# A two-layer diffusion backbone: the expert phase's row table built by matrix products, its overflow loop in threes, and the scan's first inversion level on VectorE

### What does this kernel compute?

```
def step(S, inp):
    r_t, w_t, k_t, v_t, a_t, b_t = inp
    sa = jnp.einsum('bhvk,bhk->bhv', S, a_t)
    S = S * w_t[:, :, None, :] + sa[..., None] * b_t[:, :, None, :] + v_t[..., None] * k_t[:, :, None, :]
    y = jnp.einsum('bhvk,bhk->bhv', S, r_t) if emit else None
    return S, y
```

```
row_tok = jnp.full((n_rows,), n_tok, jnp.int32).at[dest].set((order // TOP_K).astype(jnp.int32))
def expert_block(args):
    rows, e = args
    xb = t_pad[rows]
    h = jax.nn.silu(xb @ w1[e]) * (xb @ w3[e])
    return h @ w2[e]
```

### What was edited?

There are three edits.

1. Expert phase, table. The DRAM table, its clearing, the scatters and the load of 128 numbers for each block are taken out. VectorE splits each row number into a block number q and a place m within the block (four instructions for all tokens), and then makes, for each tile of tokens and each choice, two matrices: a 128 x 128 one that is 1 where the column is m, and a 128 x 56 one that holds the token number where the column is q. PE adds up their products in one PSUM bank: 20 products in layer 0, 16 in layer 1. VectorE copies the sum, a table of 128 places x 56 blocks, to SBUF as integers (`idx`), and each gather takes its column of it. The one-hot matrices lie in buffers (`xg`, `yo`) that aren't needed yet. SyncE loads two constants for it. The work on the order of experts (L2328 to L2335) moves ahead of the work on their room, so that `ids_done` comes before `nov_done`.
2. Expert phase, overflow loop: 9 passes of three blocks each in place of 27 passes of one; a pass is skipped when its first block isn't used.
3. Scan phase. Level 0 is no longer on PE: VectorE turns G's half by 32 x 32 blocks, masks it and adds the identity (`first_level`), which gives `T` after level 0; `begin_t` puts that T into the PSUM banks, and levels 1 to 5 go on as before. `read_out(1)` comes directly after `update(1)` on PE, `take_out(1)` ahead of the levels on ScalarE, `advance(1)` after the turns of level 0 on VectorE. SyncE loads a small identity for both halves, two more DMAs at the start of the phase.

The core of the diff:

```diff
-OVER = max(most_over(layer) for layer in range(DEPTH))
+TRIO = 3
+OVER = -(-max(most_over(layer) for layer in range(DEPTH)) // TRIO) * TRIO
...
+                for z in range(NZ):
+                    sp.dma_start(eye2[half[z]], ins["k_ident"][0:C, 0:C]).then_inc(c_in, 16)
...
+                    def first_level(j):
+                        dve.wait_ge(g_done, i * 4 + (2 * j + 2))
+                        for z in range(NZ):
+                            dve.transpose(Ym[half[z], j], G[par][half[z], j, z, :, C:P])
+                        dve.drain()
+                        dve.tensor_tensor(Ym[:, j], Ym[:, j], levels[:, 0, :].unsqueeze(1).broadcast_to([P, CH, C]),
+                                          ALU.mult)
+                        dve.drain()
+                        dve.tensor_tensor(T[:, j], Ym[:, j], eye2[:].unsqueeze(1).broadcast_to([P, CH, C]), ALU.add
+                                          ).then_inc(t1_done, 1)
...
                         take_g(0)
+                        first_level(0)
                         take_g(1)
-                    if behind and not ahead:
+                        first_level(1)
+                        for j in range(PAIR):
+                            turn_t(0, j)
+                    if behind:
                         advance(1)
-                    for l in range(LEVELS if ahead else 0):
+                    for l in range(1, LEVELS if ahead else 0):
...
                         if j == 0:
                             pe.wait_ge(g_done, k * 4)
-                            pe.sem_inc(pe_step, 1)
+                        pe.wait_ge(t1_done, i * PAIR + (j + 1))
+                        pe.sem_inc(pe_step, 1)
                         for z in range(NZ):
-                            pe.matmul(bank(2 + j)[half[z]], eye(z), eye(z).unsqueeze(1).broadcast_to([C, CH, C]),
-                                      start=True, stop=True)
+                            pe.matmul(bank(2 + j)[half[z]], eye(z), T[half[z], j], start=True, stop=True)
...
                     if behind:
                         update(1)
+                        read_out(1)
                     if ahead:
                         for j in range(PAIR):
                             begin_t(j)
-                    for l in range(LEVELS if ahead else 0):
+                    for l in range(1, LEVELS if ahead else 0):
                         for j in range(PAIR):
                             up(l, j)
-                        if l == 0 and behind:
-                            read_out(1)
...
-            with eng.Fori(0, OVER) as i:
-                with eng.If(i < used):
-                    block(i)
+            with eng.Fori(0, OVER // TRIO) as g:
+                with eng.If(g * TRIO < used):
+                    for j in range(TRIO):
+                        block(g * TRIO + j)
...
-                pool.wait_ge(rows_done, 1)
-                for t in range(t0, NT):
-                    for j in range(2):
-                        pool.indirect_dma_start(net.table, bass.IndirectOffsetOnAxis(net.row[:, t, j:j + 1], 0),
-                                                token[:, t:t + 1], None).then_inc(scattered, 16)
-                pool.wait_ge(scattered, 16 * 2 * n)
+                pool.wait_ge(table_done, 1)
                 for k, (row0, _, _, _) in enumerate(blocks):
...
-                    pool.dma_start(idx[b][:], net.table[ds(row0, P), :]).then_inc(idx_in[b], 16)
-                    pool.wait_ge(idx_in[b], m * 16)
-                    pool.sem_inc(pool_step, 1)
-                    pool.indirect_dma_start(xg[b][:], None, net.f, bass.IndirectOffsetOnAxis(idx[b][:, 0:1], 0)
+                    pool.indirect_dma_start(xg[b][:], None, net.f,
+                                            bass.IndirectOffsetOnAxis(idx[:, row0 // P:row0 // P + 1], 0)
...
+                dve.tensor_scalar(place_q[:, T], rowf[:, T], 1.0 / P, -(P - 1) / (2.0 * P), ALU.mult, ALU.add)
+                dve.drain()
+                dve.tensor_scalar(place_q[:, T], place_q[:, T], ROUND, None, ALU.add)
+                dve.drain()
+                dve.tensor_scalar(place_q[:, T], place_q[:, T], ROUND, None, ALU.subtract)
+                dve.drain()
+                dve.scalar_tensor_tensor(place_m[:, T], place_q[:, T], float(-P), rowf[:, T], ALU.mult, ALU.add)
+                dve.drain()
+                dve.wait_ge(t_in, 32)
+                for t in range(t0, NT):
+                    for j in range(2):
+                        i = 2 * (t - t0) + j
+                        dve.tensor_scalar(in_block(i), iota[:], place_m[:, t, j:j + 1], None, ALU.is_equal)
+                        dve.tensor_scalar(of_block(i), iota[:, 0:NB], place_q[:, t, j:j + 1], token[:, t:t + 1],
+                                          ALU.is_equal, ALU.mult)
+                        dve.drain()
+                        dve.sem_inc(hot_done, 1)
...
-                dve.sem_inc(rows_done, 1)
+
+                dve.wait_ge(table_ps, 1)
+                dve.tensor_copy(idx[:], ps[:, 7, 0:NB])
+                dve.drain()
+                dve.sem_inc(table_done, 1)
...
-                pe.wait_ge(rows_done, 1)
+                for i in range(2 * n):
+                    pe.wait_ge(hot_done, i + 1)
+                    mm = pe.matmul(ps[:, 7, 0:NB], in_block(i), of_block(i), start=(i == 0), stop=(i == 2 * n - 1))
+                mm.then_inc(table_ps, 1)
```

More of the change, by code:

```diff
@@ L1457, in step @@
                         take_u(1)
-                    for l in range(TOP if ahead else 0):
+                        take_out(1)
+                    for l in range(1, TOP if ahead else 0):
                         for j in range(PAIR):
                             take_t(l, j)
-                        if l == 1 and behind:
-                            take_out(1)
-                    if behind and not ahead:
-                        take_out(1)
                 steps(act, step)
@@ L1620, in up @@
                                 mm = pe.matmul(bank(j)[half[z], h, :], G[par][half[z], j, z, h, C:P],
-                                               T[half[z], j, h, :] if l > 0 else eye(z), start=True, stop=True)
+                                               T[half[z], j, h, :], start=True, stop=True)
                         mm.then_inc(y_ps, 1)
                     def grow(l, j):
-                        pe.wait_ge(ym_done, i * (LEVELS * PAIR) + (at_step(l, j) + 1))
-                        if l > 0:
-                            pe.wait_ge(tt_done, i * (TOP * PAIR) + (at_step(l - 1, j) + 1))
+                        pe.wait_ge(ym_done, i * (TOP * PAIR) + (at_step(l, j) + 1))
+                        pe.wait_ge(tt_done, i * (TOP * PAIR) + (at_step(l, j) + 1))
                         pe.sem_inc(pe_step, 1)
@@ L1633, in grow @@
                                 if l < TOP:
-                                    mm = pe.matmul(o, TT[half[z], j, h, :] if l > 0 else eye(z), y, start=False,
-                                                   stop=True, skip_group_check=True)
+                                    mm = pe.matmul(o, TT[half[z], j, h, :], y, start=False, stop=True,
+                                                   skip_group_check=True)
                                 else:
@@ L2104, in expert_phase @@
         w2 = [sb(f"w2{b}", [P, HF, D]) for b in range(3)]
-        idx = [sb(f"idx{b}", [P, 1], I32) for b in range(NX)]
         xg = [sb(f"xg{b}", [P, D]) for b in range(NX)]
@@ L2122, in expert_phase @@
         w1_free, w3_free, w2_free = sem("w1_free"), sem("w3_free"), sem("w2_free")
-        idx_in = [sem(f"idx_in{b}") for b in range(NX)]
         x_in = [sem(f"x_in{b}") for b in range(NX)]
@@ L2303, in _ @@
                 dve.drain()
+                one = grid[0:1]
+                dve.tensor_tensor(one, rank[0:1, :].unsqueeze(1).broadcast_to([1, NE, NE]),
+                                  pos_row[:].unsqueeze(2).broadcast_to([1, NE, NE]), ALU.is_equal)
+                dve.drain()
+                dve.tensor_tensor(one, one, e_row[0:1, :].unsqueeze(1).broadcast_to([1, NE, NE]), ALU.mult)
+                dve.drain()
+                dve.tensor_reduce(blk[:, OVER + 1:], one, AX.X, ALU.add)
+                dve.drain()
+                dve.tensor_copy(net.blocks[:, OVER + 1:], blk[:, OVER + 1:])
+                dve.drain()
+                dve.sem_inc(ids_done, 1)
                 dve.tensor_scalar(tmp[:], rank[:], float(nT + nD + nS), 64.0, ALU.min, ALU.mult)
@@ L2391, in extra @@
                 def extra(i):
+                    dve.tensor_copy(ov_row[:], idx[:, ds(i + K, 1)])
+                    dve.drain()
+                    dve.sem_inc(ov_idx, 1)
                     turn_x(i + K)
```

88 lines of the change are left out of this document (42 added, 46 removed).

### What did one profiled run look like?

How to read it: one execution, slowest core, us unless ns; L and a number is a source line. 1 busy time by engine, 2 the same in 40 slices (tenths; PEclk the granted TensorE clock), 3 DMA queues, 4 the chain that set the end, 5 groups by cost and what they waited for, 6 DMA issues and landing times. The chain is left out here.

```text
span 5470.5 us, 98507 instructions
## 1 busy us (share of the span) xinstructions
PE 4422.4 (81%) x40362; PEld 2616.4 (48%) x40362; DVE 2266.9 (41%) x3271; ACT 1204.2 (22%) x1958; POOL 654.9 (12%) x598
## 2 busy tenths in 40 slices
PE   5798958978988673999936988698888868399991
PEld 0343525657887341444413444365778754144440
DVE  1265426745554571111132654376455538211114
ACT  0121116732222000100101221276222211001011
POOL 0132310000000322000010333100000013100001
PEclk7898968989999886999977999799999989699995
DMA  8566451022221525899945565301222233589994
GB/s 370 185 165 201 140 203 31 22 60 73 58 61 38 180 96 160 328 379 396 391 177 196 164 199 153 105 24 33 73 67 63 57 109 129 172 329 382 410 385 142
DMA packets 256977, 944.71 MB, mean 173 GB/s; under 512 B 41276, under 2 KB 103996, under 8 KB 229976
## 3 DMA queue, kind: packets, MB, share of 16 engines
q1 hardware_dynamic: 197304, 767.01, 38.9%
q0 software_dynamic: 24656, 87.09, 6.0%
q10 hardware_dynamic: 34640, 84.96, 4.1%
HBM read 730.16 MB, written 169.52 MB: 164 GB/s over the span
## 5 line engine op out<-in xcount | busy, mean ns | idle before, releaser
L755 PE MATMUL ps<-w,hT 128*128 128x480 f32 (+1 forms) x2240 | 909.7, 566 | 23.9 <-DMA hT<-s_hT 22.6
L2429 PE MATMUL ps<-w,xT 128*128 128x512 f32 (+1 forms) x2272 | 795.1, 596 | 7.5 <-DVE xT L2376 7.5
L755 PEld LDWEIGHTS ps<-w,hT 128*128 128x128 f32 x2240 | 435.6, 197 | 475.1 <-issue 424.9
L2429 PEld LDWEIGHTS ps<-w,xT 128*128 128x128 f32 (+1 forms) x2272 | 313.1, 168 | 442.4 <-issue 431.9
L2381 DVE TENSOR_TENSOR sg<-sg,ps 128x512 f32<-128x512 f32 x56 | 38.5, 688 | 1087.8 <-ACT sg L2245 1087.8
L2429 PE MATMUL ps<-w,hT 128*128 128x512 f32 (+1 forms) x1136 | 394.8, 594 | 3.3 <-ACT hT L2236 3.3
L1074 DVE TENSOR_REDUCE nm<-ps 128x1 f32<-128x1280 f32 (+1 forms) x216 | 295.8, 1370 | 179.6 <-PE ps L1165 179.5
L1165 PE MATMUL ps<-KT,qs 32*128 32x512 f32 (+3 forms) x1200 | 288.0, 598 | 97.1 <-DMA KT<-s_qkT 72.9
L2027 PE MATMUL ps<-w,yT 128*128 128x512 f32 x576 | 274.8, 639 | 22.3 <-DVE xg L1918 17.5
L1032 ACT ACTIVATE work<-ps,nm 128x1280 f32<-128x1280 f32 (+1 forms) x216 | 265.9, 1231 | 118.1 <-DVE nm L1074 113.9
L2429 PEld LDWEIGHTS ps<-w,hT 128*128 128x128 f32 (+1 forms) x1136 | 154.8, 168 | 203.8 <-issue 198.5
(11 more groups left out here) (281 smaller groups left out, 5759.0 us busy)
## 6 DMA issues: line engine op xcount, KB each, us to landing
w<-in_e_w SPq DMA_DIRECT2D x192, 2048.0 KB, 16.2
wt<-in_w_mod SPq DMA_DIRECT2D x16, 3072.0 KB, 24.6
s_ye<-yo ACTq DMA_DIRECT2D x56, 512.0 KB, 11.5
w<-in_w_in ACTq DMA_DIRECT2D x12, 1920.0 KB, 17.8
ra<-s_scan SPq DMA_DIRECT2D x160, 128.0 KB, 2.8
kb<-s_scan SPq DMA_DIRECT2D x160, 128.0 KB, 2.8
x<-s_x SPq DMA_DIRECT2D x36, 512.0 KB, 4.8
pf<-po SPq DMA_DIRECT2D x20, 840.0 KB, 5.3
```

Of the source, the lines that this page charges most:

```text
L755: mm = pe.matmul(ps[:, c, 0:n], hT[i % 2][:, t, :], w[:, c, t, 0:n], start=(t == 0), stop=(t == DT - 1))
L2429: mm = pe.matmul(ps[j * m:(j + 1) * m, bank, :], xs[:, t, j * m:(j + 1) * m], w[:, t, cols], start=(t == 0), stop=(t == nt - 1), skip_grou ...
```

### How fast was the old version?

| | |
|---|---|
| median of 3 runs | 5462.58 us (5460.55 to 5465.83) |
| profiled execution, its own time | 5472.22 us |
| its span | 5470.5 us |
| PE, VectorE, ScalarE, GpSimd busy | 81%, 41%, 22%, 12% |
| mean granted TensorE clock | 0.896 of full speed |
| scan phases | 1146.2 to 1778.6 us, 3817.5 to 4452.3 us |
| expert phases | 2039.2 to 2804.6 us, 4664.9 to 5376.2 us |

### What happened to the run time?

Change in run time: -2.5%.

The changed kernel takes 5328.6 us (median of 4 runs, 5316.7 to 5337.1) against 5464.2 (4 runs): ratio 0.975, 95% interval 0.9728 to 0.9771, 135.6 us faster, 18 more than the 117.2 of the forecast. The profiled execution is its fastest, 5316.7 with a span of 5314.7.

The account below looks back on a forecast made before the run. Phases run serially behind barriers, bounded by PE's wait for the first gather, overflow passes and the scan chain. Savings 37.9 + 28.8 + 19.2 + 31.3 = 117.2 us off 5472.2 give 5355.0, as a median 5345; range 5300 to 5385.

Parts of the forecast that it names:

- Table: Experts, row numbers to PE's first transposition: 30.2 us for 68.1 in layer 0, saving 37.9; layer 1 saves 28.8.
- The pair: Experts' table, two one-hot matrices on VectorE: 0.6 us a pair, bounds 0.4 and 0.9; 20 pairs, 12.0 us.
- the gather behind the weights: Experts, first gather to PE: 12.6 us while weights stream, rather than 4.5 on quiet queues.
- Overflow loop: End of the experts: 9 skipped passes for 27, ScalarE ending last at 0.44 and 0.55 us each; 19.2 us saved.
- Rival 3: Overflow loop: each pass fetches code twice at 3.39 us, losing 37 us per layer; 24 us faster, 5439; chance 0.05.
- Scan: Scan phase: 46 us gained over 20 steps, less 1.7 for loads and 13 for the clock: 31.3 us saved.
- the first level: Scan, level 0 moved to VectorE: PE's sum of level 1 starts 2.3 us sooner a step, 46 us over 20 steps.
- rival 4: Scan: half-height transposition costs four times 0.71 us; 170 us more, 53 us lost overall, 5515; chance 0.03.
- The clock, -13: Scan, PE's new 2 us idle between begin_t's halves: clock falls in a third of steps, 2 us each, 13 lost.
- Rival 2: Scan: the clock falls in every step, costing 40 us instead of 13; 90 us faster overall, 5372; chance 0.15.
- The move of `read_out(1)`: Scan: some 2 us of PE work moved behind update(1), where PE has nothing else to do; effect nothing.
- rival 1: Gather takes the quiet 4.5 us and new scan idle doesn't lower the clock: 146 us faster, 5316; chance 0.19.

Follow-up runs that it names:

- experiment 7: The changed kernel with SyncE waiting for the first gathered block before issuing weights beyond expert 0's first loads: 5308.3 us, 0.9717 of the kernel before.
- experiment 5: The changed kernel with four more 64x512 products on PE per step, filling the idle between the halves of begin_t: 5320.5 us, 0.9739 of the kernel before.
- experiments 3 and 4: 3: changed kernel, read_out(1) left between the first level's halves, 5399.5 us (0.9879); 4: that kernel, its products also run unused behind update(1), 5368.6 us (0.9821).

### Why was the prediction right, and where it was not?

- **Table: right.** The chain is 29.6 and 26.6 us, forecast 30.2 and 27.8; saved 38.5 and 30.0, forecast 37.9 and 28.8. The pair (0.63 for 0.6), the overflow arithmetic on the path and the gather behind the weights (11.7 and 11.3 for 12.6) came as worked out, and experiment 7 shows why the gather took the slow value. By times alone the table gave 59.4 (51 to 68 by the interval) of 66.7.
- **Overflow loop: right in its mechanism.** Nine passes of 0.45 and 0.61 us on ScalarE, forecast 0.44 and 0.55. Alone it gave 13.3 us (7 to 20) of 19.2. Rival 3 had a wait of 3.39 us twice in every pass: one branch of such a length came, on PE in layer 1, hidden behind ScalarE. Of the rule in the Trainium skill ("Runtime: NRT & Kernel Launch", "Instruction fetch mechanics"), that a taken branch to code outside the fetched window waits for it, the traces show at most single long branches, 3.7 to 4.0 us, in layer 1 in threes and in both layers with 27; not one in each pass.
- **Scan: the term that failed.** Forecast 31.3, measured 65.1 alone (59 to 77) and 57.1 between the two profiles. Of its working, the first level is 3.0 us a step (3.3 over the whole step), not 2.3: 60 to 66 us instead of 46. VectorE's consecutive instructions overlap: two turns take 1.30 us where one takes 0.71, and the state's first instruction starts before they end. From the last mask of G (ends 1639.47) to the sum it is 6.30 us, where the forecast had 6.8, and that mask ends 0.6 late, not 0.8. The half-height transpositions are 1.43 for two, as forecast, so rival 4 falls.
- **The clock, -13: nearly right, by a guess.** The idle between the halves of `begin_t` is there (1.83 us for the forecast's 2) and brings the clock down in 2 and 5 of 18 steps at some 3 us each, where the forecast had a third of the steps at 2 us; it gave no row for the third (experiment 5). Rival 2, a fall in every step, didn't come. With 60 to 66 us for the level, less the forecast's 1.7 for the loads, which no run shows by itself, and 6 to 15 for the clock the scan comes to 43 to 58: the profiles' 57.1 lies at its upper end, the runs' 65 above it, and what is left isn't located.
- **The move of `read_out(1)`, costed at nothing.** That is what it costs, since PE had nothing else to do there, and the sum has the move in it. What the forecast didn't see is that the scan's gain hangs on it: it is worth 7 us by itself and 72 to 77 with level 0 on VectorE. Left empty, the same idle time lowers the clock, and the product comes to stand on the path. By the ratios of experiments 3 and 4, 0.9879 - 0.9821 of before, 32 us, is the clock, and 0.9821 - 0.9748, 40 us, goes with the product's place on the path (and that of `take_out(1)` on ScalarE), of which the stretch to the sum shows 1.6 us in each of 18 steps, 28. Without the move rival 2's mechanism is there, at another place than it named.
- **The sum was nearer than its parts, which is partly luck**: a scan 26 to 34 us too small, table and loop 13 too large by the single runs (by the two profiles' phases they are 86.0 for the forecast's 85.9). The time, 5328.6, lies in the range 5300 to 5385, between the forecast and rival 1's 5316; of rival 1's two open points the one about the clock came in part, the quiet gather didn't until experiment 7 made it.

### What carries over to other kernels?

When work leaves PE for another engine, price what PE does in the time that it leaves empty: here the level moved without independent products in that gap gained nothing, the products moved without the level gained 7 us, both together 65, and even products that nobody uses paid. Where two engines' chains end together, shorten both or neither. A small transfer on which all else waits goes ahead of the bulk loads, if these have slack.

### What was not expected of the hardware?

- Added work made the kernel faster: 32 unused products a step, 5368.6 against 5399.5 us, the clock in the stretch behind them 1.00 instead of 0.55 to 0.69.
- Idle times of 2.01 and 1.27 us with 1.72 us of work between lowered the clock (median of `begin_t`'s products 1057 ns); one of 1.83 us with PE busy on both sides did in 2 and in 5 of 18 steps (median of `begin_t`'s products 611 ns in the first of these profiles).
- Two executions of unchanged code differ by 5 and 3 us in attention (411.3 and 416.4, 331.9 and 335.2), while the expert phases agree within 3 and 1 us over six profiles (717.3 to 719.9 and 670.8 to 671.5): how much a difference of a few us between two profiles means depends on the phase.
